# Streaming the retention keys and values of two tile pairs against one load of the weights

### What does this kernel compute?

```python
mod = (silu(cond) @ w_ada + b_ada)[:, None, :]           # 6 * 1024 columns
sh1, sc1, g1, sh2, sc2, g2 = split(mod, 6)
h = rms_norm(x, norm1_g) * (1 + sc1) + sh1
rq, rk, rv, rg, mqk, mv, mo, mgate = split(h @ w_in)     # 4 heads x 128 for each part
# retention, per chunk of 128 tokens and per direction:
k = rope(rk * HD ** -0.5)
s_new = s * chunk_decay + einsum('bhsd,bhse->bhde', k * to_end, v)
# mLSTM: mk = silu(centred_conv(mk)), v = mv, gates from mgate
x = x + g1 * (concat(ret_y, ml_y) @ w_out)
x = x + g2 * (square(relu(h2 @ w_ff1)) @ w_ff2)          # h2 with sh2, sc2
```

### What was edited?

Pairs 0 and 1 now stream rk and rv together: a chunk of weights is used by pair 0 and, one chunk later, by pair 1, in all 8 banks of PSUM; the gates of pair 0 follow after the stream. The x tile of pair 1 is loaded whole after the first piece of weights, pair 0's x has a place of its own, and modulation slices stand earlier among the pieces. The norm of both pairs is applied chunk by chunk from a copy in SBUF. GpSimd sums the squares of pair 1, VectorE those of pair 0 and of the pairs from 2 on. The 96 quarter slices move from pairs 0 to 5 to pairs 1 to 6 (8 in pair 1, 20 in each of the pairs 2 to 5, 8 in pair 6).

```diff
-    POINTS = 8
+    POINTS = 10
     GROUPS = PAIRS + 2
     JOBS = ["gate", ("rk", 0), ("rv", 0), ("rk", 1), ("rv", 1), ("mk", 0), ("mk", 1), ("mk", 2), ("mk", 3),
             ("mv", 0), ("mv", 1), ("T", 0), ("T", 1)]
-    STREAMED = JOBS[0:5]
+    FIRST_PAIRS = 2
+    STREAMED = JOBS[1:5]
     PIECES = 8
-    BY_DVE = [i for i, job in enumerate(JOBS) if job[0] in ("rv", "mk")]
-    BY_ACT = [i for i in range(len(JOBS)) if i not in BY_DVE]
     BLOCK_OF = {"rk": 0, "rv": 1, "mk": 2, "mv": 3}
+
+    def jobs_of(p):
+        return JOBS if p >= FIRST_PAIRS else [job for job in JOBS if job not in STREAMED]
+
+    STREAM = [(p, job) for p in range(FIRST_PAIRS) for job in STREAMED]
+    ORDER = STREAM + [(p, job) for p in range(PAIRS) for job in jobs_of(p)]
+    ACT_READS = ([(p, ("rk", t)) for p in range(FIRST_PAIRS) for t in range(2)]
+                 + [(p, job) for p in range(PAIRS) for job in jobs_of(p) if job[0] not in ("rv", "mk")])
+    DVE_READS = ([(0, ("rv", 0)), (0, ("rv", 1)), (0, ("mk", 0)), (1, ("rv", 0)), (0, ("mk", 1)), (0, ("mk", 2)), (1, ("rv", 1)),
+                  (0, ("mk", 3))] + [(p, job) for p in range(1, PAIRS) for job in jobs_of(p) if job[0] in ("rv", "mk")])
+    STREAM_BANKS = [6, 4, 3, 1, 0, 2, 7, 5]
+    BANK_OF = dict(zip(ORDER, STREAM_BANKS + [(i + 3) % BANKS for i in range(len(ORDER) - len(STREAM))]))
+    BEFORE, held = {}, {}
+    for at in ORDER:
+        BEFORE[at], held[BANK_OF[at]] = held.get(BANK_OF[at]), at
+    QUARTERS_AT = [0] * POINTS + [1] * 8 + [0] * (POINTS - 8) + [2] * POINTS * (PAIRS - 3) + [2] * 4 + [0] * (POINTS - 4)
+    H0_AT, H1_AT = (1, 2, 4, 6), (3, 5, 7, 8)
...
         norm_col = norm_ps[:, 508:511]
         st_ps = m.ps("st", [P, 2, HEADS, HD])
         half = norm_ps
+        root0, root1, ssum1 = ssum, sq[:, 0, :], vw[:, :, :].rearrange("p h e -> p (h e)")[:, (4 + 2 * HEADS) * TILES:(4 + 2 * HEADS) * TILES + PW]
+        rope1 = sq[:, 1, 0:2 * HD].rearrange("p (t a e) -> p t a e", t=2, a=2)
         sig0 = sq[:, :, :].rearrange("p k n -> p (k n)")[:, 0:D]
         early = vw[:, :, :].rearrange("p h e -> p (h e)")
...
+            load_constants(logit_loaded, (logit, "logit"))
             load_x(0)
             load_modulation(0)
             load_modulation(1)
             load_constants(first_loaded, (keep["ident"], "ident"), (b_ada, "b_ada"), (norm1, "norm1"))
             load_piece(0)
-            sp.dma_start(keep["wg_raw"][:, 1, :], a["w_gate"]).then_inc(wg_loaded, 16)
+            sp.dma_start(x[:, :, 0:PW], a["x_other"][1]).then_inc(x1_loaded, 16)
             load_modulation(2)
-            load_constants(logit_loaded, (logit, "logit"))
+            load_modulation(3)
             load_piece(1)
-            load_modulation(3)
             load_constants(const_loaded, (gbias, "gate_bias"), (dist, "dist"), (dmask, "dmask"), (count, "count"),
                            (keep["tdir"], "tile_dir"))
             load_modulation(4)
+            load_modulation(5)
             load_piece(2)
-            load_modulation(5)
-            load_second(0)
             load_modulation(6)
+            load_modulation(7)
             load_piece(3)
-            load_modulation(7)
-            load_second(1)
             load_piece(4)
-            load_second(2)
+            load_piece(5)
             sp.dma_start(rope[:, :, :, :], a["rope_other"][0]).then_inc(rope_loaded, 16)
-            load_piece(5)
-            load_second(3)
             sp.dma_start(state[:, :, :, :], a["st_ret"]).then_inc(s_loaded, 16)
+            sp.dma_start(keep["wg_raw"][:, 1, :], a["w_gate"]).then_inc(wg_loaded, 16)
+            sp.wait_ge(halves, FIRST_PAIRS)
+            sp.dma_start(rope1, a["rope_other"][1]).then_inc(rope1_loaded, 16)
             load_piece(6)
             load_piece(7)
             for p in range(PAIRS):
-                if p:
+                if p >= FIRST_PAIRS:
                     load_x(p + 1)
                 if p == 0:
                     load_tables(0)
...
+            def modulate_chunk(g, c):
+
+                src = x0 if g == 0 else x
+                if g < FIRST_PAIRS:
+                    act.wait_ge(scaled_chunk, (H0_AT, H1_AT)[g][c])
+                    act.wait_ge(gain_step, 2 * (c + 1))
+                else:
+                    act.wait_ge(xn_ready, g + 1 - FIRST_PAIRS)
+                for k in range(c * CK, (c + 1) * CK):
+                    last = act.activation(src[:, k, columns(g)], src[:, k, columns(g)], ACT.Identity, scale=keep["gain1"][:, k:k + 1],
                                           bias=keep["mod"][:, k:k + 1])
-                    if k % CK == CK - 1:
-                        last.then_inc(h_ready, 1)
...
             act.wait_ge(cond_ready, 1)
+
+            def logarithms():
+
+                act.wait_ge(logit_loaded, 16)
+                act.activation(lgabs[:, :], logit[:, :], ACT.Abs).then_inc(lg_act, 1)
+                act.wait_ge(lg_act, 1)
+                act.activation(lgabs[:, :], lgabs[:, :], ACT.Exp, scale=-1.0).then_inc(lg_act, 1)
+                act.wait_ge(lg_act, 2)
+                act.activation(lgabs[:, :], lgabs[:, :], ACT.Ln, bias=1.0).then_inc(lg_act, 1)
+
+            def decays():
+
+                act.wait_ge(const_loaded, 16 * 5)
+                act.wait_ge(lg_dve, 2)
+                for d in range(2):
+                    for h in range(HEADS):
+                        g = keep["lg"][:, 4 * d + h:4 * d + h + 1]
+                        act.activation(wboth[:, d, h, :], dist[:, d, :], ACT.Exp, scale=g).then_inc(lg_act, 1)
+                        act.activation(cdec[:, 4 * d + h:4 * d + h + 1], count[:, d:d + 1], ACT.Exp, scale=g).then_inc(cdec_ready, 1)
+
+            logarithms()
             square(0)
+            for c in range(CHUNKS):
+                if c == 0:
+                    split_weights(0)
+                    square(1, (0,))
+                modulate_chunk(0, c)
+                round_chunk(0, c)
+                if c == 0:
+                    square(1, (1,))
+                else:
+                    split_weights(c)
+                    modulate_chunk(1, c - 1)
+                    round_second(c - 1)
+                if c == 1:
+                    decays()
+            act.wait_ge(h_lo, CHUNKS)
+            split_weights(4)
+            modulate_chunk(1, CHUNKS - 1)
+            round_second(CHUNKS - 1)
+            split_weights(5)
             act.wait_ge(wg_loaded, 16)
             act.activation(wg[:, 0, :], keep["wg_raw"][:, 1, :], ACT.Copy).then_inc(wg_hi, 1)
-
-            def decays(c):
-
-                if c == 1:
-                    act.wait_ge(logit_loaded, 16)
-                    act.activation(lgabs[:, :], logit[:, :], ACT.Abs).then_inc(lg_act, 1)
-                    act.wait_ge(lg_act, 1)
-                    act.activation(lgabs[:, :], lgabs[:, :], ACT.Exp, scale=-1.0).then_inc(lg_act, 1)
-                    act.wait_ge(lg_act, 2)
-                    act.activation(lgabs[:, :], lgabs[:, :], ACT.Ln, bias=1.0).then_inc(lg_act, 1)
-                if c == CHUNKS - 1:
-                    square(1, (0,))
...
+            def stream_chunk(p, c):
+
+                pe.wait_ge(w_lo, c + 1)
+                if p == 0:
+                    pe.wait_ge(h_lo, c + 1)
+                else:
+                    pe.wait_ge(h1_lo, c + 1)
+                    pe.wait_ge(root_copied, 2)
+                for k in range(c * CK, (c + 1) * CK):
+                    for job in STREAMED:
+                        if p == 0:
+                            left, at = hT, slice(job[1] * TH + 1, job[1] * TH + 1 + P)
+                        else:
+                            left, at = h1, slice(job[1] * P, (job[1] + 1) * P)
+                        last = product(pe, bank_at(p, job), 1, lambda b, _: left[:, b, k, at],
+                                       lambda b, _: w[0][:, BLOCK_OF[job[0]], b, k, :], first=(k == 0), final=(k == KT - 1))
+                        if k == KT - 1:
+                            last.then_inc(done, 1)
+
             sum_squares(0)
             spread_norms(0)
+            stream_chunk(0, 0)
+            sum_squares(1)
+            spread_norms(1)
+            for c in range(1, CHUNKS):
+                stream_chunk(0, c)
+                stream_chunk(1, c - 1)
+            stream_chunk(1, CHUNKS - 1)
+            retention_state(0)
...
+
+            def copy_root(g):
+
+                dve.wait_ge(norm_spread, g + 1)
+                dve.tensor_copy((root0[:, :], root1)[g], norm_ps[:, 0:PW]).then_inc(root_copied, 1)
+
+            def normalise_chunk(g, c):
+
+                k = slice(c * CK, (c + 1) * CK)
+                at = (x0[:, k, :], x[:, k, 0:PW])[g]
+                dve.wait_ge(root_copied, g + 1)
+                dve.tensor_tensor(at, at, (root0[:, :], root1)[g].rearrange("p (o n) -> p o n", o=1).to_broadcast([P, CK, PW]), ALU.mult
+                                  ).then_inc(scaled_chunk, 1)
 
...
```

(161 more changed lines are left out.)

309 lines of the change are left out of this document (164 added, 145 removed).

### What did one profiled run look like?

One profiled execution on the slowest core, in us unless ns is written; L12 is line 12 of the kernel. 1 busy time (PEld: TensorE's weight loads), 2 busy tenths in 40 slices (PEclk: granted clock), 3 DMA queues, 4 the chain that ended last, 5 costly groups with the idle time before them and its releaser, 6 DMA issues. The chain is left out here.

```text
span 923.5 us, 13412 instructions; the slowest of 8 cores (908.1 to 923.5 us)
## 1 busy us (share of the span) xinstructions
PE 839.9 (91%) x5198; PEld 755.6 (82%) x5198; DVE 578.8 (63%) x1214; ACT 372.6 (40%) x637; POOL 21.0 (2%) x28
## 2 busy tenths in 40 slices
PE   0677799999999999999887989999699999999995
PEld 0557689898988889897576877878599999999995
DVE  4769646564656646478666785675556798734341
ACT  1553632343332433425742343443435655533330
POOL 1000000000000000000000000000000000000000
PEclk9979799999999999999989997999889999999997
DMA  8993322314141232242858622340545666455421
GB/s 229 304 310 110 98 81 75 116 58 133 58 136 49 82 103 79 96 128 88 251 153 215 212 69 69 95 149 16 180 148 171 217 228 206 141 179 155 151 83 52
DMA packets 60702, 126.34 MB, mean 137 GB/s; under 512 B 8216, under 2 KB 33432, under 8 KB 60000
## 3 DMA queue, kind: packets, MB, share of 16 engines
q1 hardware_dynamic: 60416, 125.38, 44.2%
q10 hardware_dynamic: 224, 0.12, 0.0%
HBM read 115.17 MB, written 10.17 MB: 136 GB/s over the span
## 5 line engine op out<-in xcount | busy, mean ns | idle before, releaser
L135 PE MATMUL oth_acc<-oth_w,oth_hT 128*128 128x512 f32 x336 | 135.2, 402 | 3.4 <-DVE oth_w L895 3.4
L136 PE MATMUL oth_acc<-oth_w,oth_hT 128*128 128x512 f32 x336 | 134.4, 400 | 0.0
L137 PE MATMUL oth_acc<-oth_w,oth_hT 128*128 128x512 f32 x336 | 134.3, 400 | 0.0
L135 PEld LDWEIGHTS oth_acc<-oth_w,oth_hT 128*128 128x128 f32 x336 | 64.7, 193 | 18.1 <-issue 3.0
L135 PE MATMUL mlp_acc<-mlp_fT,mlp_w 128*128 128x294 f32 x256 | 77.0, 301 | 0.0
L137 PEld LDWEIGHTS oth_acc<-oth_w,oth_hT 128*128 128x128 f32 x336 | 64.3, 191 | 15.4
L136 PE MATMUL mlp_acc<-mlp_hT,mlp_w 128*128 128x296 f32 x256 | 76.8, 300 | 0.0
L135 PE MATMUL mlp_acc<-mlp_hT,mlp_w 128*128 128x296 f32 x256 | 76.8, 300 | 0.0
L137 PE MATMUL mlp_acc<-mlp_hT,mlp_w 128*128 128x296 f32 x256 | 76.4, 299 | 0.0
L136 PEld LDWEIGHTS oth_acc<-oth_w,oth_hT 128*128 128x128 f32 x336 | 64.7, 193 | 14.2
L136 PE MATMUL mlp_acc<-mlp_fT,mlp_w 128*128 128x294 f32 x256 | 76.3, 298 | 0.0
(11 more groups left out here) (312 smaller groups left out, 1970.3 us busy)
## 6 DMA issues: line engine op xcount, KB each, us to landing
first_raw<-in_w_ff SPq DMA_DIRECT2D x32, 512.0 KB, 3.9
mlp_raw<-in_w_ff SPq DMA_DIRECT2D x32, 512.0 KB, 3.7
oth_ada<-in_w_ada SPq DMA_DIRECT2D x96, 128.0 KB, 2.2
own_w_raw<-in_w_heads SPq DMA_DIRECT2D x24, 512.0 KB, 4.3
oth_stage<-in_w_ada SPq DMA_DIRECT2D x8, 1024.0 KB, 13.4
x<-in_x_other SPq DMA_DIRECT2D x6, 1040.0 KB, 7.6
oth_w_raw<-in_w_in SPq DMA_DIRECT2D x8, 512.0 KB, 14.1
oth_w_raw<-in_w_in SPq DMA_DIRECT2D x4, 1024.0 KB
```

The source lines that it names most:

```text
L135: pe.matmul(acc, left(1, k), right(0, k), start=(first and k == 0), stop=False)
L136: pe.matmul(acc, left(0, k), right(1, k), start=False, stop=False)
L137: last = pe.matmul(acc, left(0, k), right(0, k), start=False, stop=(final and k == n - 1))
```

### How long did it take before?

| what | value |
|---|---|
| median of 3 runs | 918.87 us |
| the profiled execution's own time | 925.96 us |
| its span on the slowest core (core 5) | 923.5 us |
| spans of the 8 cores | 908.1 to 923.5 us |
| granted TensorE clock, by core | 0.959 to 0.976 |
| TensorE (PE) busy | 839.9 us, 91% |
| VectorE (DVE) busy | 578.8 us, 63% |
| ScalarE (ACT) busy | 372.6 us, 40% |
| GpSimd (POOL) busy | 21.0 us, 2% |
| matmuls 128x512 of this stage (L135 to L137) | 1008, mean 400 to 402 ns |

### What was predicted before the run?

The prediction took TensorE, idle or at low clock between 30 and 120 us, to set the end. It summed 26.6 + 0.7 for the start - 13 for what stays to about 14.5 us won, giving 904.5 us, range 898 to 912.

### What happened to the run time?

Slower: a run takes 1.1% more time than it did.

With the change the kernel takes 931.51 us (median of 4 runs, 924.99 to 943.15) against 919.21 us before (4 runs, 917.75 to 921.16); the ratio is 1.0109, with a 95% interval of 1.0072 to 1.0146. It is slower, and 904.5 us was forecast. The ratios in this document leave out slow runs, here the one of 943.15 us, which is over 1.5% above the fastest run of the same kernel. The time is that of the slowest core, and the cores are granted different clocks: the profiled executions took 925.64 us after and 925.96 us before, with slowest cores of 923.2 and 923.5 us, and do not show the difference of the medians.

What follows compares the result with a forecast made beforehand.

Steps and rivals of the forecast that it cites:

- what sets the end: To 120 us: TensorE sets the end, idle 18.4 us between 30 and 120 us, with 8.2 us more lost to low clock.
- The start: Start of the stream: TensorE's first products come at about 29 us instead of about 32 us; 0.7 us in the sum.
- the size of a chunk's work: Stream, pairs 0 and 1: a slice of weights feeds 2 x 24 matmuls of about 0.4 us, some 19 us.
- who sets the pace: Stream: loads set the pace before; after, 3 to 4 MB land in about 11 us and are no longer waited for.
- the wait after the first slice: After the first slice of weights: new wait of about 3.5 us, VectorE waiting for the second pair's column sums.
- the hand-over from pair 0 to pair 1: Between pairs 0 and 1: about 4 us idle and 3 us of low clock stay.
- the hand-over to pair 2: New hand-over to pair 2: costs 1 us.
- the other side: Keys and values of four tiles plus last pair's eight slices stall TensorE, cancelling the gain: about 922 us; slower given 0.05.
- the crowd of keys and values: Keys and values of four tiles, which VectorE and ScalarE must rotate, weigh and read while banks wait; part of the slower case.

### Why was the prediction wrong?

**The main cause of the measured outcome.** Two things meet. The gain that was forecast never arises: a chunk of weights takes 15.9 us, because VectorE and ScalarE wait for one another in it, and behind pair 1 TensorE waits 7.6 us for the column sums of pair 2. And the eight modulation slices moved into the last pair make that pair longer. The end of a pair is marked by VectorE's last key product in it. Averaged over the 8 cores, that of pair 5 comes 0.8 us later than in the kernel before, and the last pair takes 68.1 us in place of 62.2. With only those eight slices moved from the last pair to idle spots of pairs 0 and 1, the last pair took 62.6 us, where the changed kernel took 67.9 on the same chip; the median was 949.5 us against 950.5. With that and, in addition, the modulation sums in VectorE's gaps, and the slices of pair 1 behind the column sums of pair 2, the median was 936.7 us; the changed kernel had 950.5 and the kernel before 942.3 on that chip (ratio to before 0.9985, 0.9925 to 1.0045). So the three together account for the loss in the total; what each is worth there is not shown, only in stage time.

**Right: what sets the end.** The prediction put the whole gain into TensorE's idle time before 120 us. TensorE is full from 170 us to the end of pair 5 in both kernels, and its idle time in the first 120 us is what could be won. The start did come earlier, as forecast: TensorE's first product of the stream starts at 29.4 us, where it was 32.3 us. (The forecast's terms as written come to 14.3 us of gain; it has about 14.5.)

**Wrong, the step that failed first: the size of a chunk's work.** The prediction took 0.4 us for a matmul, from the mean in the profile, and so 19 us of TensorE work per chunk of weights for two pairs, longer than anything else in a chunk. The trace of the kernel before already had matmuls starting at 36.08, 36.31 and 36.54 us, 0.23 us apart: the 0.4 us overlap. A chunk is 48 x 0.23 = 11 us, less than the 15.9 us that it took. The Trainium skill, page "Perfetto Trace Analysis", section "Tensor Engine Instruction (MATMUL, LD_WEIGHTS)", says that the profiler computes the end of a matmul and does not observe it. In this trace each record reaches 0.17 us past the start of the next, so the lengths cannot be added up. The time per matmul has to be read from start to start.

**Wrong: who sets the pace.** The prediction said that the loads set it before the change, at 300 GB/s, and that TensorE would set it after. The first half is borne out: in the kernel before, VectorE paused 2.73 and 3.51 us for loads in the last two chunks, and the DMA engines were 98% busy from 30 to 60 us. The second half is not. In the changed kernel a chunk takes 15.9 us, where chunks for one pair had taken 7.8 to 11.4 us: VectorE pauses 3.65 us for ScalarE's rounding of the weights and 1.83 us for that of the activations, and works through four modulation sums (4.7 us) in between, while the loads pause for a buffer that these sums must free (81% busy from 30 to 60 us; the queue that issues them waited 20.2 us for these sums from 25 to 80 us). Moving the sums of two chunks into the two pauses brought the last chunk to 11.6 us, with the same loads running faster (324 GB/s in place of 243). So doubling TensorE's work per chunk bought little: more work per chunk also put pair 1's norm, rounding and rests into the same chain, and the sum of the forecast has no term for that chain. The Trainium skill, page "TensorE: Matmul & The Clock Gate", section "Architectural detail: the array is 16× 32×32, not 1× 128×128", says that VectorE and ScalarE have strict first-in, first-out queues; the trace agrees, as the ready sums stood still behind a waiting split of weights.

**Wrong: the wait after the first slice.** About 3.5 us were forecast, with VectorE waiting for the column sums of the second pair. On the slowest core these were there at 37.12 us and no wait stands before it; VectorE then waited 3.41 us for ScalarE's rounding of the weights, and TensorE waited 1.20 us for the norm and 4.63 us for the activations, 5.8 us in all.

**Better than forecast: the hand-over from pair 0 to pair 1.** 7 us of idle time and low clock were left in the sum; TensorE was idle for 0.7 us there (at 124 us), and the granted clock was 1.00 from 100 to 136 us.

**Wrong: the hand-over to pair 2.** It was put at 1 us. Pair 1 has lost its retention products and takes 42.0 us in place of 53.3, too short to hide the norm of pair 2, whose column sums stand behind four modulation slices that VectorE must wait for. TensorE waited 7.6 us, and the granted clock was 0.86 from 120 to 150 us. With no slices in pair 1 the wait was 1.6 us in place of 7.3 on the same core, with another 1.4 us for the norm behind it, and the pair took 35.0 us.

**Named only as the other side: the slices in the last pair.** The prediction had them, with the crowd of keys and values, in its sentence on the slower case, gave that 5%, and put them at nothing in its sum. They cost twice. Their loads are issued ahead of the store of the last keys, which went out 4.5 us behind the store of the values (0.5 us with the slices elsewhere), and ScalarE waited 7.44 us for it, where it had waited 5.08 us for TensorE before. Then VectorE waits for them (2.9 us for the last two) and sums them ahead of the norm of the core's own tokens, for which TensorE waited 3.9 us.

**Still open.** Of the 6.6 us by which the last pair ended late in the first chip's profiles, the stage behind it made up about 4 us. Two waits of TensorE for VectorE in that stage are shorter, 5.3 and 0.3 us in place of 6.1 and 1.5 us (means of 8 cores), which is 2.0 us; why they are, and where the rest is, is not known. On the first chip two of the four runs of the changed kernel took 925.0 and 925.6 us, 6 us over the kernel before; in the other two, of 937.4 and 943.2 us, two cores were granted 0.93 to 0.94. Whether the change brings that clock about is not shown, as the kernel before had such cores too on the two chips on which the variants ran. On the second of these, with all three causes mended, every core was granted 0.81 from 80 to 120 us with TensorE busy throughout, where six of eight cores had 0.99 or more with the changed kernel (one execution of each): the waits of TensorE shrank by 11 us, but VectorE's last key product of pair 5 came only 1.1 us earlier. Among cores granted 0.93 to 0.95 over the whole run, the mean span was 918.2 us with all three mended, 931.3 us with the changed kernel and 922.3 us before.

### What carries over to other kernels?

Read the cost of a pipelined matmul from start to start. Before giving an engine more work per load, add up what the other engines will then do per load, with their waits for one another: here the pauses did end with loads before the change, and the chain behind them was the next limit. Filler work in an in-order queue, on an engine or among the DMA issues, should stand behind what the next stage waits for, never with more pieces at one point than there are buffers. Shortening one part of a software pipeline also shortens the cover for whatever was hidden behind it. And compare granted clocks before a total: a wait removed need not show there.

### What had not been expected of the hardware

GpSimd's column sums and VectorE's modulation sums slowed one another where they overlapped. GpSimd and VectorE in the changed kernel, first chunk:

```profile
29.98 1.60 POOL L1228 TENSOR_TENSOR oth_sq<-oth_sq 128x520 f32<-128x520 f32 x1 [1.24 <-ACT oth_sq L547]
31.66 1.61 POOL L1230 TENSOR_TENSOR oth_sq<-oth_sq 128x260 f32<-128x260 f32 x1
```

```profile
29.22 1.21 DVE L991 SCALAR_TENSOR_TENSOR oth_stage<-oth_stage,oth_cond 128x1024 f32<-128x1024 f32 x1
...
30.36 2.30 DVE L991 SCALAR_TENSOR_TENSOR oth_stage<-oth_stage,oth_cond 128x1024 f32<-128x1024 f32 x1
...
32.59 1.76 DVE L991 SCALAR_TENSOR_TENSOR oth_stage<-oth_stage,oth_cond 128x1024 f32<-128x1024 f32 x1
```

A modulation sum of 1.21 us took 2.30 and 1.76 us, and GpSimd's 128x260 addition took 1.61 us, where the one just before it, at 28.01 us, took 0.73 (the profile's spans on GpSimd are rough). On the 8 cores sums that overlap a GpSimd addition take up to 2.3 us, and those of the later chunks, with no GpSimd work beside them, 1.22 us on core 6. The loss can fall on either side: on core 4 the sum at 29.59 us took 1.22 us and the 128x520 addition beside it, at 29.83 us, 2.13 us. The Trainium skill, page "GPSIMD Engine Reference", section "1. Specifications", says that the two share their SBUF interfaces when a VectorE instruction has two SBUF inputs, as the modulation sums have; the rows agree. Moving work to GpSimd thus was not free here: three sums took 2.2 us longer together (2.30 + 1.76 + 1.76 against 3 x 1.21), on the chain that sets the pace.
